# Two-layer hybrid decoder trunk: gaps of 96 and 32 bytes between operand buffers in SBUF

## The diff under test

Two tensors that nothing reads or writes are allocated, one of 24 float32 per partition (96 bytes) behind `ring_down`, and one of 8 (32 bytes) behind `hn_lo`. All that is allocated behind the first starts 96 bytes later (`br_*`, `tT_*`, `ring_up`, `arena`, `hn`, `hn_lo`), and all behind the second 128 bytes later (`hT_*`, `ring_odd`, `xs`, `ring_params`, the constants and the small tiles). `ring`, `w_hi`, `w_lo`, `ys_*` and `ring_down` stay. No instruction is added or taken away.

```diff
         ring_down = sb("ring_down", [P, 2, UNIT])
+        sb("apart_from_weights", [P, 24])
 
         with nc.sbuf_tensor("br_hi", [P, 2, BLK], F32R) as br_hi, nc.sbuf_tensor("br_lo", [P, 2, BLK], F32R) as br_lo:
             pass
...
         hn_lo = sb("hn_lo", [P, NT, D], F32R)
+        sb("apart_from_both", [P, 8])
 
         with nc.sbuf_tensor("hT_hi", [P, DC, T], F32R) as hT_hi, nc.sbuf_tensor("hT_lo", [P, DC, T], F32R) as hT_lo:
             pass
```

## The program it belongs to

```python
h = rmsnorm(x, norm1_gain[l])
proj = jnp.einsum('bsd,de->bse', h, w_in)            # all projections of the mixer
br_a = gla_branch(q_a, k_a, v_a, og_a, glow_a, ...)  # linear attention
br_b = rglru_branch(x_b, y_b, ...)                   # recurrent branch
br_c = dilated_branch(qkv[:, :, 0], qkv[:, :, 1], qkv[:, :, 2], positions, ...)
merged = sum(gates[:, :, n] * jnp.einsum('bsw,wd->bsd', br, w_branch[n])
             for n, br in enumerate((br_a, br_b, br_c)))
x = x + jnp.einsum('bsd,de->bse', merged, w_out)
h = rmsnorm(x, norm2_gain[l])
x = x + moe_ffn(h, router_w, router_b, w_gate[l], w_up[l], w_down[l])   # 16 experts, top 2
```

## Where the time went without the edit

| what | value |
|---|---|
| time, median of 3 runs | 1096.01 us (1096.0 to 1096.13) |
| the profiled execution's own time | 1096.19 us |
| its span | 1094.4 us |
| granted TensorE clock, mean | 0.999 |
| TensorE busy | 1075.6 us (98%) |
| weight loads on TensorE busy | 745.8 us (68%) |
| VectorE busy | 574.5 us (52%) |
| ScalarE busy | 469.4 us (43%) |
| DMA | 313.67 MB, mean 287 GB/s |
| chain that ended last | PE 94%, DVE 3%, ACT 1%, issue 1%, DMA 1% |

### Its profile

The page is one execution under the profiler, slowest core; times in us unless marked ns, Lnnn a source line. Parts: engine busy times, 40 slices in busy tenths (PEclk is TensorE's granted clock), DMA queues, the critical chain, the costliest instruction groups (busy, mean ns, idle before and its releaser), DMA issues.

```text
span 1094.4 us, 14420 instructions
## 1 busy us (share of the span) xinstructions
PE 1075.6 (98%) x5828; PEld 745.8 (68%) x5828; DVE 574.5 (52%) x915; ACT 469.4 (43%) x766; POOL 13.5 (1%) x9
## 2 busy tenths in 40 slices
PE   7999999999999999999989999999999999999998
PEld 6998888888876344434479988888888853434433
DVE  7669774556565123223286687745575642323222
ACT  5677565566543001001266856655655521010101
POOL 2000000000000000000020000000000000000000
PEclk9999999999999999999999999999999999999999
DMA  9544544253796999999964354452449979999995
GB/s 372 218 154 174 199 166 154 77 231 154 305 427 268 431 429 428 426 428 429 422 238 184 128 220 154 154 190 80 191 159 378 393 307 430 425 428 428 429 426 229
DMA packets 24531, 313.67 MB, mean 287 GB/s; under 512 B 3216, under 2 KB 3344, under 8 KB 6032
## 3 DMA queue, kind: packets, MB, share of 16 engines
q1 hardware_dynamic: 24192, 312.74, 70.2%
q10 hardware_dynamic: 272, 0.00, 0.0%
HBM read 311.68 MB, written 1.05 MB: 286 GB/s over the span
## 4 chain that ended last, share of the span: by engine, by line
PE 94%; DVE 3%; ACT 1%; issue 1%; DMA 1%; SPq 0%; DVEq 0%; ACTq 0%
PE slot L724 36%; PE M L1092 20%; PE slot L1124 10%; PE slot L707 8%; PE slot L950 3%; PE slot L1019 2%; PE slot L1042 1%; PE M L907 1%; PE M L884 1%; PE M L1042 1%; PE slot L647 1%; PE slot L974 1%; PE M L858 1%; PE slot L1111 1%; PE M L897 1%
## 5 line engine op out<-in xcount | busy, mean ns | idle before, releaser
L1569 DVE TENSOR_TENSOR w_lo<-ring,w_hi 128x1024 fp32r<-128x1024 f32 x198 | 239.6, 1231 | 143.0 <-ACT w_hi L1185 142.5
L1185 ACT ACTIVATE w_hi<-ring 128x1024 fp32r<-128x1024 f32 x200 | 207.5, 1053 | 97.9 <-PE slot L724 67.7
L724 PE MATMUL slot<-w_hi,hT_hi 128*128 128x512 f32 x480 | 191.3, 399 | 0.0
L724 PE MATMUL slot<-w_lo,hT_hi 128*128 128x512 f32 x480 | 187.2, 390 | 0.0
L724 PE MATMUL slot<-w_hi,hT_lo 128*128 128x512 f32 x480 | 186.9, 389 | 0.0
L2025 DVE TENSOR_TENSOR ring_down<-arena,M 128x512 f32<-128x512 f32 x16 | 11.0, 687 | 200.1 <-PE M L1092 200.1
L724 PEld LDWEIGHTS slot<-w_lo,hT_hi 128*128 128x128 f32 x480 | 90.1, 188 | 19.5
L724 PEld LDWEIGHTS slot<-w_hi,hT_hi 128*128 128x128 f32 x480 | 90.2, 188 | 18.3 <-issue 0.8
L724 PEld LDWEIGHTS slot<-w_hi,hT_lo 128*128 128x128 f32 x480 | 90.3, 188 | 18.0 <-issue 0.5
L1092 PE MATMUL M<-arena 128*64 128x512 f32 x352 | 78.1, 593 | 0.0
L707 PE MATMUL slot<-tT_hi,w_hi 128*128 128x256 f32 x256 | 73.4, 287 | 1.7 <-DVE w_lo L1569 1.7
(11 more groups left out here) (334 smaller groups left out, 1671.4 us busy)
## 6 DMA issues: line engine op xcount, KB each, us to landing
ring<-in_w_mix SPq DMA_DIRECT2D x48, 2048.0 KB, 7.8
arena<-in_w_gate SPq DMA_DIRECT2D x12, 2048.0 KB, 19.4
ring<-in_w_down SPq DMA_DIRECT2D x12, 2048.0 KB, 21.7
arena<-in_w_up SPq DMA_DIRECT2D x10, 2048.0 KB, 19.0
ring<-in_w_gate SPq DMA_DIRECT2D x10, 2048.0 KB, 19.8
arena<-in_w_down SPq DMA_DIRECT2D x8, 2048.0 KB, 17.8
ring<-in_w_up SPq DMA_DIRECT2D x8, 2048.0 KB, 20.5
ring_params<-in_w_gate SPq DMA_DIRECT2D x4, 2048.0 KB, 19.1
```

Of the source, the lines that this page charges most:

```text
L724: last = mm(o[:, t * 512:(t + 1) * 512], h[:, 2 * n + cc, t * P:(t + 1) * P], w[:, cc * 512:(cc + 1) * 512], start=n == cc == k == 0, stop ...
L1185: A(piece_of(w_hi, i), source(l, i), ACT.Copy).then_inc(hi_ready.sem, 1)
L1569: v.tensor_tensor(piece_of(w_lo, i), source(l, i), piece_of(w_hi, i), ALU.subtract)\
```

## Timing with the edit

The edit cost 0.83% of the run time.

With the two gaps the kernel takes 1105.13 us (median; 1104.89 to 1105.21) against 1096.02 us before: a ratio of 1.0083, 95% interval 1.007 to 1.0095, slower by 9.1 us or 0.8%, small but clear of noise. The profiled execution's span went from 1094.4 to 1103.4 us, with the granted TensorE clock at full speed in both (0.999 and 1.0).

What follows compares the result with a forecast made beforehand. TensorE was taken to bound the kernel. Of 33 us (2496 matmuls times 13.3 ns), the gaps would remove about a fifth: minus 7 us from 1096 gives 1089 us, between 1065 and 1098.

Steps and rivals of the forecast that it cites:

- slower as the least likely outcome: Whole kernel: chances of 0.50 for faster, 0.33 for the same and 0.17 for slower.
- TensorE bounds the kernel: Nearly everywhere in the kernel: TensorE is 98% busy and makes up 94% of the chain that ended last.
- The step that failed is the sign: fp32r products: operands starting at the same alignment likely conflict, and the gaps help, minus 7 us; faster had chance 0.50.
- The size: 2496 matmuls in groups of 480, 256 and 96: 33 us in all, about a fifth removed, minus 7 us.
- The 13.3 ns: Each fp32r matmul's time that doesn't depend on its columns: a fixed cost, or weight-load reads hindering the moving operand's.
- The comparison with the experts: Experts' plain float32 matmuls: 0.2145 us each, just over the 0.2133 us of 512 columns, so they carry almost nothing.
- The forecast's worst case: Experts' tokens in `arena`: a new conflict slows about 1020 matmuls by 13.3 ns, 14 us; nothing won in the mixer, 1110 us.

## Review

### Why the prediction was wrong

The kernel was forecast to take 1089 us, between 1065 and 1098, with slower as the least likely outcome, and took 1105.13.

Right: TensorE bounds the kernel, and an address alone can change what a matmul costs. With the attention's tokens 128 bytes behind the weights' alignment, and no other operand of the mixer's large products moved, the kernel took 1103.52 us; with weights and tokens both moved by 128 bytes it took 1095.88 us, as before. So what the two operands of TensorE cost each other depends on the distance of their starts. The Trainium skill, "TensorE: Matmul & The Clock Gate", section "Step-by-step: what each phase is for", says that loading the next weights takes no read bandwidth from the running matmul, since the two have ports of their own. The runs here don't agree that the two are free of each other: the same matmuls with the same loads beside them took 389 to 399 ns with tokens and weights aligned and 394 to 403 ns with the tokens 128 bytes further.

The step that failed is the sign: the prediction took the common alignment, distance 0, for the bad case, and the gaps for the cure. The runs show the opposite for the time-major products (tokens stationary, weights moving, 512 columns), which are most of the work. Their second and third matmul of each three took, by the distance of the tokens from the weights (w_lo and w_hi are the low and the high part of the split weights):

| distance, bytes | ns, w_lo by the tokens' high part, w_hi by their low part | from |
|---|---|---|
| 0 | 390, 389 | attention tokens, before |
| 32 | 396, 395 | branch outputs |
| 64 | 395, 395 | branch outputs |
| 96 | 397, 395 | branch outputs, after |
| 128 | 395, 394 | attention tokens, after |
| 192 | 393, 390 | attention tokens |
| 256 | 390, 390 | attention tokens |

(At 0 the branch outputs took 392 and 389.) The change took them from 0 to 96 and 128, the dear end. The main cause of the 9.1 us is this: 2016 time-major matmuls at 4 to 7 ns more each are 9.4 us of TensorE time, 6.5 of it in the three groups of 480 with the attention's tokens.

The size failed too. The 13.3 ns by which a split product exceeds its columns was taken for a conflict that the gaps could remove in part. In the time-major products no distance tried took any of it away. In the channel-major products (weights stationary, tokens moving, 256 columns) a part does go away with the distance, as the forecast had it: with the tokens at 32 or 64 bytes they took 279 ns instead of 283, and over 768 matmuls that gave back about 3 us. With gaps that put them at 32 bytes and the attention's tokens at 256, the kernel took 1094.39 us, 1.7 us less than before, although the branch outputs, at 32 bytes too, lost 1.2 us. At the change's 96 bytes the channel-major products gave back 0.7 us. What the other 9 ns are stays open.

The comparison with the experts, by which plain float32 matmuls carry almost no such cost, was misread as well. It took 0.2145 us for the time of one matmul; but these matmuls fill 64 columns of the array, and in the trace they start in pairs, 6 to 7 ns apart, with a new pair every 0.429 us. So six of them end after 1.46 us (columns of the timeline of the kernel before: start us, duration us, instruction):

```profile
419.40 1.46 PE L1092 MATMUL M<-ring_down,arena 128*64 128x512 f32 x6
```

Each lasts 0.592 us in the trace; at a step of 0.2145 us six would take 1.66. What a split product pays over its columns can't be read from them.

The forecast's worst case, experts slowed to 1110 us by the moved arena, didn't come: 64 of their matmuls took 13.73 us before and after, and moving the tokens alone, with the arena in its place, gave most of the loss.

What was in the trace and not used: runs of time-major matmuls in the kernel before start at some 0.231 us a step behind other matmuls and settle at 0.2267 us within seven to ten, as 227, 227, 226 ns over and over. That is two rhythms at one alignment, and the kernel sat in the better one. After the change such a run takes 0.232 us a step and settles too, but into a dearer rhythm: its steps go from 228 to 241 ns, every seventh is a long one, and the whole pattern comes back after fourteen to within 1 ns. With only the weights' low part moved by 128 bytes, one matmul in three, all three grew by 2 to 6 ns (1103.74 us), in a rhythm of six. So what the distance sets is better read as a rhythm of the whole stream than as a price of single matmuls. That the rhythm comes from the two reads falling into step wasn't measured directly, and how a disturbed load hands its delay on isn't settled.

### What to carry to other kernels

Where TensorE is bound by a stream of fp32r matmuls that each load a new stationary operand, the distance between the starts of the stationary and the moving operand can be worth some 5 ns a matmul, as in this kernel; read the steps from start to start in the timeline, and try a few distances within 256 bytes rather than assume that equal alignment is bad. The best distance was not the same with tokens as the stationary operand (0 or 256) as with tokens as the moving one (32 or 64), and here the operands of both kinds were moved by one edit; a layout that gives each kind its best distance was not run. A run that begins slow and settles without any wait ending says that such a rhythm exists before anything is changed.

### What the runs showed of the hardware

A time-major fp32r matmul of 512 columns goes at 0.2267 us a step where tokens and weights are aligned and at 0.232 us where the tokens start 128 bytes further, at a granted clock of full speed in both. The cost over the distance is the same again at 256 bytes (389 to 390 ns at 0, 390 at 256, 394 to 395 at 128). The steps of a long run repeat to within 1 ns, after three matmuls in the aligned kernel and after fourteen with the tokens 128 bytes further. And the cost isn't local: with the low part of the tokens alone moved by 128 bytes, the matmul beside its load and the one behind it grew by 5 and 7 ns, and the third by nothing.
